# Weight conversions in paced pieces and pre-added fp32 squares in a fused decoder layer on eight cores

## The chip, the cores and the metric

The kernel runs on all 8 cores of one Trainium2 chip. Each core works on half of one of four sequences, with no exchange between cores. The metric is the device time in microseconds of the slowest core for one execution; lower is better.

## The reference, cut to what matters

One causal decoder layer over x of shape (4, 8192, 1024) in float32:

```
a = RMSNorm(x);  [u_pool | q | k | v] = a @ w_in                  # 1024 -> 4 x 512
A = per-group linear(trailing means of u_pool over 2/4/8/16 tokens, minus the token)
B = 8-head attention with QK-norm and T5 bias; each head: windows
    (128, stride 1), (512, stride 4), (2048, stride 16), combined by their softmax sums
h = x + concat(A, B) @ w_out                                      # 1024 -> 1024
y = h + relu(RMSNorm(h) @ w_up)^2 @ w_down                        # 1024 -> 4096 -> 1024
```

RMSNorm(x) needs, for every token, the mean of the squares of its 1024 features.

## The kernel before

**Work of a core.** A core owns 4096 tokens and also needs the 2048 before them. The 6144 tokens are 12 blocks of 512; blocks 4 to 11 are its own. Activations are held transposed: 128 features on the partitions, 512 tokens along the free dimension, so that a block of x is 8 feature tiles (kt).

**Three stages.** All engines walk one list of steps, written by `make_plan` in Python, each taking its own part of each step in order; semaphores tie the engines together. (1) Projection, blocks 0 to 11: each own block is 16 groups (`proj_group`), each 8 matmuls of 128x512 into one PSUM bank, then scaled by the token's 1/rms on VectorE. q and k are normalised (ScalarE square, TensorE sum, ScalarE Ln/Exp, then VectorE for q or GpSimd for k) and stored to DRAM from five buffers `zs`; v and the pooled part are stored too. (2) Attention (`attention`), 384 units; a unit is 4 score matmuls (L839), exp on ScalarE (L988), a multiplication by the bias table on VectorE (L1171) and the products with V. 24 units are a head, 48 a pair of heads, and the 8 pairs are j = 0..3 of the two 2048-token halves c = 1, 2. K, Q and V of a pair are read back from DRAM when the previous pair has freed their buffers (`pair_loads`: K at L1326, Q at L1335, V at L1345, L1355, L1356). Units before `alone` = 204 run by themselves; the others have items of stage 3 between them. (3) The output projection and the MLP (`mlp_item`): 8 matmuls per item, the weight tile of each (256 KB in bf16) fetched from DRAM just ahead into a ring of 12.

**DMA queues.** SyncE (SP) issues nearly everything, in the order of the plan: stores, loads of K, Q and V, weight tiles. A store or load that must wait stops all behind it. GpSimd (POOL) issues the loads of x (fp32 in DRAM, cast to bf16 on the way) and the weight conversions.

**Weight conversions.** `w_out`, `w_up` and `w_down` are fp32 in DRAM and are copied once, DRAM to DRAM with a cast, into bf16 copies: 18 transfers (`CONV`, L1274 to L1278), each of 128 rows of 4096 elements, 2 MB read and 1 MB written. Their places in the plan are `CONV_AT` (12 of them in blocks 4 to 11, two in odd and one in even blocks) and units 24, 48, ..., 144 of the attention (6). GpSimd waits for nothing before it issues one; only the order of its own steps holds it back, and it has no other work in the attention.

**Mean of squares of x.** Per block, ScalarE squares two feature tiles at a time (L939, `x_square`, four instructions) into a bf16 tile `xsq` of eight; TensorE sums them over the features by 8 matmuls with a matrix of ones into one bank (L774, `x_sum`); ScalarE makes 1/rms of it. The squares of block b + 1 are placed within block b.

**What a load waits for.** `emit_load` stores with each K, Q or V load the numbers that all store semaphores will have reached at the place in the plan where the load stands. All loads whose buffers are free at the start (9 of them: pair 0, and K of pair 1) stand together in block 8, after its group 5. Those of the later pairs stand in the attention, and so wait for every store of the projection.

Of the kernel before, what the change touches and what calls it, by code (L numbers as in the profile page):

```python
# [65 lines left out]
class Plan:  # L66


    def __init__(self):
        self.steps = []  # L70
        self.total = {}
        self.n = {}
        self.banks = list(range(8))
        self.zs = []
        self.ev_end = {}
        self.open = set()
# [38 lines left out]
def x_square(P, b, s, eng):  # L115
    P.add("XQ", b=b, s=s, eng=eng, n=P.bump("x_sq_" + eng))


def x_sum(P, b, sq):
# [3 lines left out]
    P.add("XO", b=b, bank=bank, use=use, sq=sq, free=P.ev_end.get(b - 2))  # L123
# [132 lines left out]
CONV_AT = {b: (2, 10) if b % 2 else (6,) for b in range(4, NBLK)}  # L256
# [3 lines left out]
def block_thunks(P, pend, b, sq_next):  # L260
# [96 lines left out]
def emit_load(P, kind, k):  # L357
    if kind == "KL":
        P.bump("kl%d" % k["slot"], 16)
        k["stores"] = {n: P.total[n] for n in ("zst0", "zst1", "zst2", "zst3", "zst4")}  # L360
    elif kind == "QL":
        P.bump("ql%d" % k["hh"], 16)
        k["stores"] = {n: P.total[n] for n in ("zst0", "zst1", "zst2", "zst3", "zst4")}
    elif kind == "VL2":
        P.bump("vl2", 32)
        k["stores"] = {n: P.total[n] for n in ("vst0", "vst1")}
    else:
        P.bump("vl1_%d" % (k["g"] + 1), 32)
        k["stores"] = {n: P.total[n] for n in ("vst0", "vst1")}
# [3 lines left out]
PROJ_SEMS = ("x_ld0 x_ld1 x_ld2 x_sq_act x_sq_pool x_on x_rs x_dg x_rt mm u_carry u_pool u_edge u_mm ust0 ust1 ust2 ust3 w_a w_b "  # L373
# [3 lines left out]
def attention(P, pend, loads, fill, conv_at, alone):  # L377
# [4 lines left out]
    for idx in range(0, n + 2, 2):  # L382
# [23 lines left out]
        for i in range(done, max(done, upto)):  # L406
# [6 lines left out]
            if s in (15, 23):  # L413
# [5 lines left out]
                for g in ((2 * half, 2 * half + 1) if hh else ()):  # L419
# [5 lines left out]
                    pend.append([1 + g % 2, ex])  # L425
            for ld in [x for x in loads if x[0] <= i + 1]:
# [94 lines left out]
def make_plan():  # L521
# [5 lines left out]
    for s in range(4):  # L527
        x_square(P, 0, s, "act")
        w_fold(P, "k", (2 * s, 2 * s + 1))
    P.add("GJ")  # L530
    P.banks = [4, 5, 6, 7, 0, 1, 2, 3]
    x_sum(P, 0, "act")
    x_column(P, 0)
    for b in range(4):
        for i, t in enumerate(block_thunks(P, pend, b, "act")):
# [5 lines left out]
    loads = [ld for c in (1, 2) for j in range(4) for ld in pair_loads(P, c, j)]  # L541
    for b in range(4, NBLK):
        for i, t in enumerate(block_thunks(P, pend, b, "act")):
# [19 lines left out]

    P.banks = [b for b in P.banks if b < 2]
# [889 lines left out]
```

## Time and profile before

| | |
|---|---|
| median of 3 runs | 1730.71 us (1721.97 to 1959.81) |
| the profiled execution | 1722.68 us, of which the span on the slowest core 1721.1 us |
| spans of the 8 cores | 1705.2 to 1721.1 us |
| TensorE / VectorE / ScalarE / GpSimd busy | 90% / 47% / 41% / 9% of the span |
| projection / attention alone / the rest | to 404 us / 404 to 613 us / 613 to 1721 us |

A row of instruction groups gives line, engine, operation, output and input, count, then busy time and mean duration. "L839" is line 839 of the kernel before. "SPq" and "POOLq" are the issuing of a DMA by SyncE and GpSimd. A DMA share of 1.0 means that all 16 DMA engines had a packet under way all the time. The granted clock (PEclk) is a share of 2.4 GHz.

### The profile page before, as it was taken

To read this page: it belongs to the slowest core of one execution; us is meant where nothing else is said; L and a number is where in the kernel's file an instruction comes from. 1 tells how busy PE (TensorE), PEld (TensorE's weight loads), DVE (VectorE), ACT (ScalarE), POOL (GpSimd) and SP (SyncE) were. 2 spreads that over 40 slices of the span, in tenths; PEclk is the share of its full clock that TensorE was granted. 3 is DMA by queue.
4 is the path that set the end of the run, shared out by engine and by line. 5 is a ranking of instruction groups with operands and counts; after the bars stand their busy time and mean duration, and the time that the engine had idled before them with its cause. 6 is when DMAs were issued, how large, how long until landed. Compare 5 with 4: busy or idle time off the path is not lost.

```text
span 1721.1 us, 31685 instructions; the slowest of 8 cores (1705.2 to 1721.1 us)
## 1 busy us (share of the span) xinstructions
PE 1544.1 (90%) x10101; PEld 804.9 (47%) x10256; DVE 810.6 (47%) x1329; ACT 697.8 (41%) x1197; POOL 147.4 (9%) x146
## 2 busy tenths in 40 slices
PE   3996999597376759999999999999999999999999
PEld 1443444244376635455555555554444444444444
DVE  2466775476377744544544554452332332333330
ACT  3655875466378724423532442341131131221220
POOL 1323442243000000000000000000000000000000
PEclk8999999898689879999999999999999999999999
DMA  9799889957967735756675765556765765756553
GB/s 181 173 185 171 128 145 192 197 116 124 118 185 219 211 93 187 216 180 201 198 221 155 240 198 155 181 178 181 214 195 169 231 181 172 227 177 184 171 159 117
DMA packets 167838, 306.57 MB, mean 178 GB/s; under 512 B 36608, under 2 KB 74624, under 8 KB 164800
## 3 DMA queue, kind: packets, MB, share of 16 engines
q1 hardware_dynamic: 161104, 272.61, 53.3%
q0 software_dynamic: 5280, 31.61, 14.3%
q8 instruction: 91, 1.49, 0.4%
q14 instruction: 67, 0.55, 0.1%
q10 hardware_dynamic: 1296, 0.31, 0.1%
HBM read 290.93 MB, written 64.01 MB: 206 GB/s over the span
## 4 chain that ended last, share of the span: by engine, by line
PE 79%; DMA 10%; SPq 3%; issue 3%; DVE 3%; ACT 2%; POOL 0%; DVEq 0%; ACTq 0%; POOLq 0%
PE ps L911 25%; PE ps L902 24%; PE ps L801 12%; PE ps L889 7%; PE ps L839 4%; DMA ksc<-arena 4%; DMA qsc<-arena 2%; PE ps L868 1%; PE ps L877 1%; DMA arena<-xT 1%; DMA arena<-vsc 1%; PE ps L774 1%; PE ps L880 1%; DMA mixs<-arena 1%; SPq L1356 1%
## 5 line engine op out<-in xcount | busy, mean ns | idle before, releaser
L911 PE MATMUL ps<-arena 128*128 128x512 bf16 x1996 | 452.3, 379 | 2.7
L902 PE MATMUL ps<-arena 128*128 128x512 bf16 x1990 | 446.4, 380 | 3.2 <-issue 0.2
L911 PEld LDWEIGHTS ps<-arena 128*128 128x128 bf16 x2048 | 199.0, 98 | 233.2 <-issue 0.6
L902 PEld LDWEIGHTS ps<-arena 128*128 128x128 bf16 x2048 | 199.0, 98 | 232.3 <-issue 2.4
L1022 ACT ACTIVATE arena<-ps 128x512 f32<-128x512 f32 x256 | 153.0, 597 | 348.6 <-PE ps L902 329.1
L1211 DVE TENSOR_TENSOR arena<-arena 128x512 bf16<-128x512 f32 x256 | 177.0, 693 | 247.9 <-ACT arena L1022 247.9
L801 PE MATMUL ps<-arena 128*128 128x512 bf16 (+1 forms) x1254 | 289.6, 380 | 4.4 <-DVE arena L1058 3.1
L988 ACT ACTIVATE arena<-ps 128x512 bf16<-128x512 f32 x384 | 203.4, 605 | 131.9 <-PE ps L839 101.2
L1171 DVE TENSOR_TENSOR arena<-arena 128x512 bf16<-128x512 bf16 x384 | 160.4, 429 | 156.3 <-ACT arena L988 89.2
L801 PEld LDWEIGHTS ps<-arena 128*128 128x128 bf16 x1280 | 124.8, 99 | 154.2 <-issue 13.4
L839 PE MATMUL ps<-arena 128*128 128x128 bf16 x1536 | 133.7, 233 | 34.4 <-DMA arena<-qsc 22.2
L1010 ACT ACTIVATE arena<-arena 128x512 f32<-128x512 f32 x64 | 40.3, 630 | 245.4 <-DVE arena L1195 206.4
L889 PE MATMUL ps<-arena 128*128 128x512 bf16 x498 | 122.0, 387 | 17.3 <-DMA arena<-mixs 14.1
L839 PEld LDWEIGHTS ps<-arena 128*128 128x128 bf16 x1536 | 106.7, 124 | 37.5 <-issue 36.5
L1195 DVE TENSOR_TENSOR arena<-ps,arena 128x512 f32<-128x512 f32 x64 | 44.2, 691 | 159.8 <-PE ps L889 159.7
L1216 DVE TENSOR_TENSOR arena<-ps,arena 128x512 f32<-128x512 f32 x64 | 44.1, 690 | 140.2 <-PE ps L911 140.2
L889 PEld LDWEIGHTS ps<-arena 128*128 128x128 bf16 x512 | 50.0, 99 | 77.3 <-issue 23.1
L1110 DVE TENSOR_TENSOR arena<-ps,arena 128x512 f32<-128x512 f32 x80 | 66.8, 838 | 27.1 <-PE ps L801 26.0
L877 PE MATMUL ps<-arena 128*128 128x64 bf16 x1024 | 47.7, 201 | 33.1 <-DMA arena<-vsc 16.0
L1252 POOL TENSOR_TENSOR arena<-arena 128x512 bf16<-128x512 f32 x48 | 65.8, 1379 | 133.5 <-ACT arena L961 102.9
L959 ACT ACTIVATE arena<-ps,small 128x512 f32<-128x512 f32 x80 | 54.5, 682 | 48.2 <-PE ps L807 26.1
L953 ACT ACTIVATE arena<-arena 128x512 bf16<-128x512 f32 x80 | 49.7, 622 | 55.4 <-DVE arena L1110 55.3
(71 smaller groups left out, 966.0 us busy)
## 6 DMA issues: line engine op xcount, KB each, us to landing
arena<-wup_bf SPq DMA_DIRECT2D x256, 256.0 KB, 3.2
arena<-wdn_bf SPq DMA_DIRECT2D x256, 256.0 KB, 2.9
arena<-xT SPq DMA_DIRECT2D x8, 2048.0 KB, 8.9
arena<-wo_bf SPq DMA_DIRECT2D x64, 256.0 KB, 3.3
out<-arena SPq DMA_DIRECT2D x64, 256.0 KB, 2.2
arena<-vsc SPq DMA_DIRECT2D x72, 192.0 KB, 5.2
arena<-vsc SPq DMA_DIRECT2D x16, 768.0 KB, 6.7
arena<-xT POOLq DMA_DIRECT2D x22, 512.0 KB, 12.3
```

The lines of the kernel that those rows point to most:

```text
L801: t = e.matmul(o, lhsT=lhsT, rhs=rhs, start=kt == 0, stop=kt == 7)
L839: t = e.matmul(o, lhsT=lhsT, rhs=rhs, start=True, stop=True)
L877: t = e.matmul(o, lhsT=lhsT, rhs=x[:, :, par, :], start=first, stop=False, skip_group_check=True)
L889: t = e.matmul(bank(k["bank"]), lhsT=wring[k["wt"] % NW][:, j, :], rhs=mixb[:, j, :], start=j == 0, stop=j == 7)
L902: t = e.matmul(bank(k["bank"]), lhsT=wring[k["wt"] % NW][:, j, :], rhs=cT[:, j, :], start=j == 0, stop=j == 7)
L911: t = e.matmul(bank(k["bank"]), lhsT=wring[k["wt"] % NW][:, j, :], rhs=ffT[:, 8 * q + j, :], start=q + j == 0, stop=q == 3 and j == 7)
L988: e.activation(out=PTr[i % 4], in_=bank(b), func=AF.Exp).then_inc(S["mb%d" % b], 1)
L1022: e.activation(out=rl[k["u"] % 2], in_=bank(k["bank"]), func=AF.Relu).then_inc(S["mb%d" % k["bank"]], 1)
L1110: e.tensor_tensor(out=o, in0=x, in1=y, op=ALU.mult).then_inc(S["mb%d" % bk], 1)
L1171: e.tensor_tensor(out=PT[i % 4].rearrange("p (a b) -> p a b", a=2), in0=PTr[i % 4].rearrange("p (a b) -> p a b", a=2), in1=bass.AP(tab.ten ...
L1211: e.tensor_tensor(out=ffT[:, k["f"], :], in0=r, in1=r, op=ALU.mult).then_inc(S["ff"], 1)
L1252: e.tensor_tensor(out=zs[z % 5].rearrange("p (a r) -> p r a", r=4), in0=r4(raw[z % 4]), in1=r4(rsqk[z % 2]), op=ALU.mult).then_inc(S["z_mu ...
```

## The change

Four edits.

1. **Conversions.** Each of the 18 transfers becomes eight of 16 rows (256 KB read, 128 KB written), 144 in all: 12 in each of blocks 4 to 11 (after groups 1, 2, 3, 5, 6, 7, 9, 10, 11, 13, 14, 15) and 48 in the attention, at every fourth unit from 8 to 196. GpSimd now waits before each until TensorE has finished the projection group just planned (`mm`), or in the attention the score matmuls just planned (`sc`).
2. **Squares of x.** ScalarE writes them in fp32 into one of two buffers of two feature tiles; VectorE adds the two tiles of a buffer into a bf16 tile of `xsum` (new step `XA`, 128x512, four per block); TensorE sums 4 tiles instead of 8. ScalarE waits for the add of two steps earlier before it overwrites a buffer, and the adds wait for TensorE's sum of the block before.
3. **Loads.** The 9 loads of block 8 are spread, one after every third group of blocks 8 and 9. Every load of half c = 1 waits only for the stores planned up to block 8, group 5; those of c = 2 for the stores planned up to unit 30.
4. **Start of the output projection.** `alone` goes from 204 to 212, and the items of stage 3 are spread over units 212 to 386 instead of 204 to 386.

```diff
-CONV_AT = {b: (2, 10) if b % 2 else (6,) for b in range(4, NBLK)}
+CONV_AT = {b: (1, 2, 3, 5, 6, 7, 9, 10, 11, 13, 14, 15) for b in range(4, NBLK)}
...
         for s in range(4):
-            put(0.25 + 0.1 * s, lambda s=s: x_square(P, b + 1, s, sq_next))
-        put(0.75, lambda: x_sum(P, b + 1, sq_next))
+            put(0.25 + 0.1 * s, lambda s=s: x_square(P, b + 1, s))
+            put(0.32 + 0.1 * s, lambda s=s: x_add(P, b + 1, s))
+        put(0.75, lambda: x_sum(P, b + 1))
...
 def convert(P):
-    i = P.count("conv")
+    n = P.count("conv")
+    i, part = n // 8, n % 8
     P.bump("conv_o" if i < 2 else "conv_u" if i < 10 else "conv_d%d" % (i - 10), 16)
-    P.add("CONV", i=i)
+    P.add("CONV", i=i, part=part, mm=P.total["mm"], sc=P.total.get("sc", 0))
...
     if kind == "KL":
         P.bump("kl%d" % k["slot"], 16)
-        k["stores"] = {n: P.total[n] for n in ("zst0", "zst1", "zst2", "zst3", "zst4")}
+        k["stores"] = {n: P.stored[k["c"]][n] for n in ("zst0", "zst1", "zst2", "zst3", "zst4")}
...
+            if i == 30:
+                P.stored[2] = dict(P.total)
...
             if b == 8 and i == 5:
                 assert not tab
-                for ld in [x for x in loads if x[0] == 0]:
-                    loads.remove(ld)
-                    emit_load(P, ld[1], ld[2])
+                P.stored[1] = dict(P.total)
+            if P.stored and i % 3 == 2 and loads[0][0] == 0:
+                ld = loads.pop(0)
+                emit_load(P, ld[1], ld[2])
...
-    fill += spread(items[:cut], 204, 386)
-    attention(P, pend, loads, fill, (24, 48, 72, 96, 120, 144), 204)
+    fill += spread(items[:cut], 212, 386)
+    attention(P, pend, loads, fill, tuple(range(8, 200, 4)), 212)
...
-                for kt in range(8):
-                    ew.wait_ge(S["x_sq_" + k["sq"]], sqbase[k["b"]] + kt // 2 + 1)
-                    t = e.matmul(bank(k["bank"]), lhsT=onesm[:], rhs=xsq[:, kt, :], start=kt == 0, stop=kt == 7)
+                for s in range(4):
+                    ew.wait_ge(S["x_add"], 4 * k["b"] + s + 1)
+                    t = e.matmul(bank(k["bank"]), lhsT=onesm[:], rhs=xsum[:, s, :], start=s == 0, stop=s == 3)
...
+                if 4 * b + s >= 2:
+                    ew.wait_ge(S["x_add"], 4 * b + s - 1)
+                e.activation(out=xsq[s % 2], in_=aT[b % 3][:, 2 * s:2 * s + 2, :], func=AF.Square).then_inc(S["x_sq"], 1)
...
+            elif kind == "XA":
+                b, s = k["b"], k["s"]
+                ew.wait_ge(S["x_sq"], 4 * b + s + 1)
+                if b:
+                    ew.wait_ge(S["x_on"], b)
+                e.tensor_tensor(out=xsum[:, s, :], in0=xsq[s % 2][:, 0, :], in1=xsq[s % 2][:, 1, :], op=ALU.add).then_inc(S["x_add"], 1)
...
             elif kind == "CONV":
-                i = k["i"]
+                ew.wait_ge(S["mm"], k["mm"])
+                if k["sc"]:
+                    ew.wait_ge(S["sc"], k["sc"])
+                i, rows = k["i"], slice(16 * k["part"], 16 * k["part"] + 16)
                 if i < 2:
-                    e.dma_start(out=wo_bf[i], in_=w_out[i]).then_inc(S["conv_o"], 16)
+                    e.dma_start(out=wo_bf[i, rows], in_=w_out[i, rows]).then_inc(S["conv_o"], 16)
...
```

## Rows read from the trace of the kernel before

**Rows 1.** Spans and clocks of the slowest and the fastest core.

```profile
core 0: 1721.1 us, clock 0.957
core 1: 1705.2 us, clock 0.963
```

**Rows 2.** The page's 40 slices: TensorE, its clock, DMA.

```profile
PE   3996999597376759999999999999999999999999
...
PEclk8999999898689879999999999999999999999999
DMA  9799889957967735756675765556765765756553
```

**Rows 3.** Stretches: each engine's busy us, clock, DMA share, GB/s.

```profile
160.00:170.00 10.00, 2.40 (x12) 0.88 (x9) 0.00 (x0) 1.00 (x2) 0.00 (x0) 0.85 0.69 141
...
215.00:258.00 43.00, 42.79 (x197) 19.43 (x199) 31.45 (x43) 31.42 (x49) 19.46 (x20) 1.00 0.89 145
...
310.00:320.00 10.00, 0.00 (x0) 0.00 (x0) 1.51 (x2) 2.26 (x3) 3.00 (x3) 0.50 0.93 287
...
460.00:470.00 10.00, 0.00 (x0) 0.00 (x0) 0.00 (x0) 0.00 (x0) 0.00 (x0) 0.50 0.98 118
...
490.00:600.00 110.00, 82.56 (x1559) 76.52 (x1557) 87.58 (x182) 92.26 (x180) 0.00 (x0) 0.92 0.67 197
...
1161.00:1204.00 43.00, 42.79 (x197) 19.51 (x200) 12.43 (x19) 5.63 (x10) 0.00 (x0) 1.00 0.62 186
```

**Rows 4.** The chain that ended last, in time: start us, us, what.

```profile
140.20 29.71 DMA ksc<-arena
...
263.05 17.84 DMA qsc<-arena
292.15 11.00 SPq L1356
305.49 9.83 DMA qsc<-arena
...
354.92 5.18 PE ps L801 x24
...
413.60 34.20 DMA ksc<-arena
...
596.85 9.82 DMA mixs<-arena
606.80 5.55 DMA arena<-mixs
```

**Rows 5.** GpSimd in order of time, its last conversions.

```profile
413.36 2.99 POOL L1278 DMA_DIRECT2D wdn_bf<-w_down  x6
```

**Rows 6.** Queues from 430 to 440 us: packets, MB, share.

```profile
q0 software_dynamic: 48, 1.05, 97.5%
q1 hardware_dynamic: 49, 0.05, 1.7%
```

**Rows 7.** Queues and POOL's issues from 172 to 280 us.

```profile
q0 software_dynamic: 1104, 8.39, 63.9%
q1 hardware_dynamic: 6660, 6.97, 24.0%
...
wup_bf<-w_up POOLq DMA_DIRECT2D x5, 1024.0 KB, 18.0
arena<-xT POOLq DMA_DIRECT2D x6, 512.0 KB, 11.3
```

**Rows 8.** Queue of SyncE from 490 to 600 us.

```profile
q1 hardware_dynamic: 14233, 21.44, 65.3%
```

**Rows 9.** Stretches of L839 alone, four matmuls to a unit.

```profile
404.00:413.00 9.00, 3.64 (x32) 2.71 (x32) 0.81 0.69 207
413.00:490.00 77.00, 21.31 (x211) 17.33 (x212) 0.70 0.95 141
490.00:600.00 110.00, 50.22 (x583) 39.69 (x581) 0.92 0.67 197
```

**Rows 10.** Single lines: count, ns min/median/max, first and last start.

```profile
L774 PE MATMUL ps<-arena,onesm x94: 379/379/634, 30.8 to 367.5; 128*128 128x512 bf16 x94
L939 ACT ACTIVATE arena<-arena x48: 1038/1040/1056, 16.8 to 359.3; 128x1024 bf16<-128x1024 bf16 x48
L1211 DVE TENSOR_TENSOR arena<-arena x256: 677/693/727, 649.9 to 1662.7; 128x512 bf16<-128x512 f32 x128
L1122 DVE SCALAR_TENSOR_TENSOR arena<-arena,small x32: 743/980/2251, 117.6 to 398.1; 128x512 bf16<-128x512 f32 x32
L1276 POOL DMA_DIRECT2D wup_bf<-w_up x8: 527/547/552, 176.5 to 348.8; - x8
```

**Rows 11.** Landing of SyncE's 256 KB weight tiles.

```profile
DMA to landing us min/median/max: 2.5/3.3/19.2
```

More of the change, by code:

```diff
@@ L112, in x_load, with x_square, x_add, x_sum @@
     P.add("XL", b=b, free_mm=P.n.get("mm_end%d" % (b - 3), 0))
-def x_square(P, b, s, eng):
-    P.add("XQ", b=b, s=s, eng=eng, n=P.bump("x_sq_" + eng))
-def x_sum(P, b, sq):
+def x_square(P, b, s):
+    P.bump("x_sq")
+    P.add("XQ", b=b, s=s)
+def x_add(P, b, s):
+    P.bump("x_add")
+    P.add("XA", b=b, s=s)
+def x_sum(P, b):
     bank, use = P.bank()
@@ L122, in x_sum @@
     P.bump("x_rs")
-    P.add("XO", b=b, bank=bank, use=use, sq=sq, free=P.ev_end.get(b - 2))
+    P.add("XO", b=b, bank=bank, use=use, free=P.ev_end.get(b - 2))
 def x_column(P, b):
@@ L359, in emit_load @@
         P.bump("kl%d" % k["slot"], 16)
[L360 removed]
+        k["stores"] = {n: P.stored[k["c"]][n] for n in ("zst0", "zst1", "zst2", "zst3", "zst4")}
     elif kind == "QL":
         P.bump("ql%d" % k["hh"], 16)
[L363 removed]
+        k["stores"] = {n: P.stored[k["c"]][n] for n in ("zst0", "zst1", "zst2", "zst3", "zst4")}
     elif kind == "VL2":
         P.bump("vl2", 32)
[L366 removed]
+        k["stores"] = {n: P.stored[k["c"]][n] for n in ("vst0", "vst1")}
     else:
         P.bump("vl1_%d" % (k["g"] + 1), 32)
[L369 removed]
+        k["stores"] = {n: P.stored[k["c"]][n] for n in ("vst0", "vst1")}
     P.add(kind, **k)
[L373 removed]
+PROJ_SEMS = ("x_ld0 x_ld1 x_ld2 x_sq x_add x_on x_rs x_dg x_rt mm u_carry u_pool u_edge u_mm ust0 ust1 ust2 ust3 w_a w_b "
              "z_sq k_bones k_rs z_mul_q z_mul_k zst0 zst1 zst2 zst3 zst4 vst0 vst1").split()
@@ L527, in make_plan @@
     for s in range(4):
-        x_square(P, 0, s, "act")
+        x_square(P, 0, s)
         w_fold(P, "k", (2 * s, 2 * s + 1))
+        x_add(P, 0, s)
     P.add("GJ")
     P.banks = [4, 5, 6, 7, 0, 1, 2, 3]
-    x_sum(P, 0, "act")
+    x_sum(P, 0)
     x_column(P, 0)
     for b in range(4):
-        for i, t in enumerate(block_thunks(P, pend, b, "act")):
+        for i, t in enumerate(block_thunks(P, pend, b)):
             t()
@@ L541, in make_plan @@
     loads = [ld for c in (1, 2) for j in range(4) for ld in pair_loads(P, c, j)]
+    loads.sort(key=lambda x: x[0])
     for b in range(4, NBLK):
-        for i, t in enumerate(block_thunks(P, pend, b, "act")):
+        for i, t in enumerate(block_thunks(P, pend, b)):
             t()
@@ L562, in joined @@
         load_mix(P, 0)
+    assert loads[0][0] > 0
     P.banks = [b for b in P.banks if b < 2]
@@ L650, in build @@
     aT = [A.take(8192).rearrange("p (k t) -> p k t", k=8) for _ in range(3)]
-    xsq = A.take(8192).rearrange("p (k t) -> p k t", k=8)
+    xsq = [A.take(4096, F32).rearrange("p (k t) -> p k t", k=2) for _ in range(2)]
     rstd = [A.take(2048, F32) for _ in range(2)]
@@ L1271, in pool @@
             elif kind == "CONV":
-                i = k["i"]
+                ew.wait_ge(S["mm"], k["mm"])
+                if k["sc"]:
+                    ew.wait_ge(S["sc"], k["sc"])
+                i, rows = k["i"], slice(16 * k["part"], 16 * k["part"] + 16)
                 if i < 2:
-                    e.dma_start(out=wo_bf[i], in_=w_out[i]).then_inc(S["conv_o"], 16)
+                    e.dma_start(out=wo_bf[i, rows], in_=w_out[i, rows]).then_inc(S["conv_o"], 16)
                 elif i < 10:
-                    e.dma_start(out=wup_bf[i - 2], in_=w_up[i - 2]).then_inc(S["conv_u"], 16)
+                    e.dma_start(out=wup_bf[i - 2, rows], in_=w_up[i - 2, rows]).then_inc(S["conv_u"], 16)
                 else:
-                    e.dma_start(out=wdn_bf[i - 10], in_=w_down[i - 10]).then_inc(S["conv_d%d" % (i - 10)], 16)
+                    e.dma_start(out=wdn_bf[i - 10, rows], in_=w_down[i - 10, rows]).then_inc(S["conv_d%d" % (i - 10)], 16)
     def sp(e):
@@ L1401, in sp @@
             ew.wait_ge(S["st%d" % i], P.total["st%d" % i])
-    sqbase = {k["b"]: k["n"] for k in P.steps if k["kind"] == "XQ" and k["s"] == 0}
     with nc.allow_non_contiguous_dma(reason="small constant loads"), nc.Block() as block:
```

30 lines of the change are left out of this document (11 added, 19 removed).

## The prediction

> **What bounds the kernel now.** The cores first: the slowest spans 1721.1 us, the fastest 1705.2, at nearly one clock [rows 1], so one cause serves all, and I work on core 0. In the 40 slices [rows 2] TensorE is full from slice 16 on (645 us), and earlier has four dips: the start, 129 to 172, 301 to 344, and 387 to 645. After the last dip nothing can be gained except by removing TensorE work: in a stretch such as 1161 to 1204 it is busy 42.79 of 43 us at clock 1.00 [rows 3]. In the dips the DMA line reads 9 or more. So the reader should look for who waits on a transfer.
>
> The chain names them [rows 4]. A store of K at 140 takes 29.7 us, and TensorE is nearly idle from 160 to 170. A store of Q at 263 takes 17.8 us, then SyncE is held 11.0 us inside the burst of loads of block 8, and another store of Q takes 9.8; TensorE does nothing from 310 to 320. The last store of K, 128 KB, takes 34.2 us from 413.6, and from 460 to 470 no engine works at all while DMA is at 0.98 [rows 3]. What fills DMA there: GpSimd issued its last six conversions together at 413 [rows 5], and from 430 to 440 the software queue moves 48 packets in 97.5% of the engines' time while SyncE's queue gets 49 packets, 0.05 MB [rows 6]. The queues thus take turns packet by packet, and the conversion's packets are 22 KB against 1 KB (1.05 MB / 48; 0.05 MB / 49). One lasts 0.975 x 160 / 48 = 3.25 us of an engine. A conversion of 1.05 MB is 48 packets, 9.7 us of all 16 engines. Every load of pair 1 in the attention waits behind that store of K, by the code's store counts.
>
> **Part 1, squares.** Removed: 4 matmuls per block on TensorE, 48 in all. A matmul of this shape takes 5.18 / 24 = 0.216 us back to back [rows 4]; L774's 379 ns is latency [rows 10]. 48 x 0.216 = 10.4 us, all in the projection, where TensorE is full between the dips. Added: 48 adds on VectorE, two fp32 inputs and bf16 out. The nearest row is L1211, 693 ns with the same types and size [rows 10]: 2.8 us per block. VectorE is busy 31.45 of 43 us in a normal stretch [rows 3], 23.3 us of a 31.9 us block (148 matmuls); with 2.8 it is 26.1 of 31.1. It is hidden by TensorE as long as VectorE stays below a block. At the upper bound of 2.25 us, the longest L1122 (two SBUF inputs, beside GpSimd) [rows 10], it would be 9.0 us, VectorE 32.3 us, and each block 1.2 us longer. I take 0.69 to 0.98 and cost nothing. L1122's spread from 743 to 2251 ns shows that such an instruction can be stretched when GpSimd works. The Trainium skill (SBUF — State Buffer, "Who interferes with whom") says that a VectorE instruction with two SBUF inputs and a GpSimd instruction that reads SBUF exclude each other, the second waiting for the first to end; by that rule the adds would sit near the 0.98 to 2.25 end, which is a friction of up to 8 x 1.2 = 10 us, inside my range. ScalarE's squares have the same 1024 elements, 1.04 us [rows 10], now with fp32 output; I price the change at nothing, between 0 and 0.1 us each, ScalarE being busy 31.4 of 43. Its new wait, for the add two steps back, stands two groups behind that add in the plan; queued behind it are the square, Ln and Exp of q and k, whose results are used two groups later. At the start the sum comes one add later: +1 us.
>
> **Part 2, conversions in the projection.** The volume is the same: 12 x 9.7 / 8 = 14.5 us of DMA per block. From 172 to 280 the software queue holds 63.9% = 69 us for 5 conversions and 3 blocks of x, so x costs (69 - 48.5) / 3 = 6.8 us a block, and SyncE's 24.0% of 108 us is 26 us, 7.7 a block [rows 7]. Sum 29 us of 31.1: DMA is nearly full but not the bound. What changes is latency. Now a store that meets a conversion meets three 22 KB packets per engine, 9.7 us, two conversions or x behind it more. Afterwards it meets one packet of 8 KB, 9.7 / 8 = 1.2 us. The five buffers of z give a store at least about five groups, 9 us, before anyone waits; 17 to 30 us break that, 5 us don't. In block 8 the 9 loads no longer stand together. They are 6 MB, which the queue moves at about 21.44 MB / 71.8 us = 0.30 MB per us [rows 8], 20 us of DMA, now over 47 us beside 29 of 31 already used. Blocks 8 and 9 are thus overbooked by about 15 us, and the software queue, with x two blocks ahead, can carry that. I keep a third: the idle time of the two dips, 13 and 20 us (43 less TensorE's busy time in the slices), goes from 33 to 7 us. Ends: 0 and 20.
>
> Added on GpSimd: 84 more issues in the projection at 0.55 us [rows 10], 10.5 per block, 5.8 us on top of 14.4 (19.46 of 43 in a normal stretch [rows 3]), so 20 of 31. Its new wait stands before the window adds and k's multiplication of the same group; these were at most one group early, and their readers (VectorE's pooled part, SyncE's store) come one or more groups later. Covered by the PSUM banks; if not, 1 us per block. For all such frictions I add 2 us.
>
> **Part 3, the attention alone.** Now it runs from 404 to 613 us. Units: (32 + 211 + 583) / 4 = 206 to 600 us [rows 9]. The 53 units from 413 to 490 take 77 us; the 146 from 490 to 600 take 110, 0.753 each. ScalarE would allow 92.26 / 146 = 0.63 [rows 3]. SyncE's queue needs 0.653 x 110 / 146 = 0.49 us of DMA per unit [rows 8], and the conversions will add 1.2 us per 4 units, 0.30. Together 0.79 per unit, more than 0.753. So the stall goes but its cause is spread, not gone: DMA becomes the floor of this stage. From unit 24 on (pair 0 is loaded ahead) 190 units x 0.79 + 24 x 0.63 = 165 us is the least; waits for V, whose buffers come free 5 us before they are needed, come on top. I take the measured 0.753 x 214 = 161 plus 4 us more at each of the three pair changes, 173. Ends: 155 (DMA shares overstate what is needed) and 195 (0.91 a unit).
>
> Then the first output item waits for the mix. The last store of c = 1 goes out at 596.85 and lands after 9.8 us, the load takes 5.6, and TensorE resumes at 613 [rows 4], 16 us later. After: the store goes out ten units before unit 214, at 369 + 204 / 214 x 173 = 534, and TensorE resumes at 550. Eight units taken out of the later, TensorE-bound stage save their TensorE time there: 82.56 / 146 = 0.57 us each [rows 3, 9], 4.5 us.
>
> **The sum.** The attention starts at 404.7 - 10.4 - 26 + 1 + 2 = 371; I write 370. It ends at 551 instead of 613, -62. The rest is 1721.1 - 613 = 1108, less 4.5. Span 551 + 1103.5 = 1654.5, plus 2 for later loads of the mix, whose place has moved, and the 1.6 us around the span: **1658 us** against 1722.7 of the profiled execution, -65 us, -3.7%. The median of before, 1730.7, is 0.5% above the profiled one and the lowest 1722.0; a change within 2% (35 us) can't be told from none.
>
> **Rivals.** (A) *The stage follows ScalarE*: SyncE's 0.49 contains waiting of packets for each other, and conversions fill gaps. 0.67 a unit is 143 us instead of 173, and no projection stall is left: 1658 - 30 - 7 + 5 (the mix then waits longer) = 1626. For it: at equal DMA share the bytes vary. Against: DMA at 0.97 to 1.06 wherever both queues are active. (B) *A piece costs 1.5 us*, as one packet alone per engine, nothing to overlap with: 12 x 1.5 + 14.5 = 32.5 us of DMA per block against 31.1, +11 over 8 blocks, and 0.375 + 0.49 = 0.87 per unit, +14, and V's loads late: 1658 + 30 = 1688. (C) *Slower than before: a piece holds its engines until it has landed.* The shortest landing of a transfer of this order is 2.5 us [rows 11]. Block: 12 x 2.5 + 14.5 = 44.5 us, +13.4 x 8 = 107; unit: 0.625 + 0.49 = 1.12, +70: 1835. It overtakes the gain from about 1.7 us a piece: 8 x (12 x 1.7 + 14.5 - 31.1) = 30 and (0.425 + 0.49 - 0.79) x 214 = 27. Against it: x's packets, (6.8 x 16) us for 288 per block, last 0.38 us for 3.6 KB, so cost follows bytes. The Trainium skill (DMA: Bandwidth & Descriptors, "Anatomy of one DMA — SWDGE (gpsimd) path") fits one GpSimd DMA at 2.0 us plus its bytes / 436 GB/s, 2.3 us for such a piece if pieces followed each other, and its section "Bandwidth" wants 1 MiB a transfer; by that rule the time would lie near (C), and no row here shows a piece that small. (D) *The burst only moves*: loads of block 8 and 9 starve beside a never empty software queue, stalls of the projection stay at 30 us and the attention takes 180: 1658 + 23 + 7 = 1688, as (B).
>
> **How the numbers follow.** Forecast 0.62; (A) 0.15; (B) and (D) together 0.17; (C) 0.03; others 0.03. Range: from (A), 1626, to (B) and (D) with the upper 8 us of frictions, 1696. Below 1688 to 1696 is faster by over 2%: forecast, (A) and a third of (B) and (D), 0.83. Within 2%: 0.13. Slower: 0.04.
>
> **What would show it.** L774 count 48. No TensorE idle in whole 10 us stretches after 170 us; stores of Q and K landing in under 12 us; 96 pieces before the attention, software packets of some 8 KB. The conversions' issues on GpSimd one per 4 units. Attention alone at 0.75 to 0.85 us a unit with DMA share near 0.9 and the longest waits on V. The first L889 at 550. From there to the end 1106 us. Wrong if: DMA share is at 1.0 in the projection with TensorE waiting (B, C), if VectorE's adds last near 2 us, or if units run at 0.67 (A).

## The result, and the profile after

The changed kernel takes 1716.13 us (median of 7 runs), the kernel before 1724.92 (7 runs); the ratio is 0.9938, 95% interval 0.9915 to 0.9962. It is faster, but by 0.6%, where 3.7% was forecast; 1716 lies outside the range of 1626 to 1696, and the change is within the 2% to which the forecast gave a chance of 0.13. In some executions of any of these kernels one die runs at a lower granted clock for part of the time; ratios leave these executions out.

First the cores, one execution (span of each from its first to its last instruction):

```profile
core 0: 1701.8 us, clock 0.959
core 5: 1714.6 us, clock 0.956
```

The slowest is now core 5. I compare core 0 with core 0 [rows 1], and where the cores differ, the mean of the eight. Three marks cut an execution: the first score matmul (L839 before, L855 after), the first matmul of the output projection (L889, L905), and the end. Means of the eight cores, us:

| | start of attention | attention alone | from the first output item to the end | span |
|---|---|---|---|---|
| before | 400.5 | 205.3 | 1107.7 | 1713.6 |
| after | 395.2 | 189.2 | 1121.4 | 1705.8 |
| difference | -5.3 | -16.1 | +13.7 | -7.8 |
| forecast | -35 | -27 | -2.5 | |

So the attention gained, though less than forecast; the projection kept nearly all of its time; and the last stage, where a small gain was forecast, lost 14 us. The answer of core 0 to the chain [rows 4], start us, us, what:

```profile
142.33 32.80 DMA ksc<-arena
...
289.33 28.24 DMA ksc<-arena
568.69 7.17 DMA mixs<-arena
575.98 6.18 DMA arena<-mixs
678.96 7.79 DMA mixs<-arena
686.87 5.26 DMA arena<-mixs
837.15 4.26 DMA mixs<-arena
841.48 5.55 DMA arena<-mixs
```

The 34 us store at 413 is gone. The slow store at 140 is still there, and in block 8 one of 28 us stands where [rows 4] has two of 18 and 10. Behind 570 stand two more pairs of a store and a load of the mix (679, 837) where the chain before had one up to 1000:

```profile
704.92 4.29 DMA mixs<-arena
709.33 5.48 DMA arena<-mixs
```

The stretches that answer to [rows 3], core 0:

```profile
170.00:180.00 10.00, 2.20 (x6) 0.91 (x7) 4.66 (x7) 2.96 (x7) 0.00 (x0) 0.50 0.57 175
...
310.00:320.00 10.00, 0.00 (x0) 0.00 (x0) 2.32 (x4) 0.51 (x1) 0.00 (x0) 0.59 0.88 201
...
413.00:490.00 77.00, 55.38 (x1013) 51.91 (x1011) 58.73 (x120) 60.95 (x120) 11.43 (x24) 0.87 0.84 181
490.00:580.00 90.00, 60.71 (x1083) 57.86 (x1079) 62.61 (x128) 66.41 (x128) 10.73 (x22) 0.85 0.92 226
```

and L855 alone, four matmuls to a unit, to be read against [rows 9]:

```profile
413.00:490.00 77.00, 34.23 (x378) 26.88 (x376) 0.87 0.84 181
490.00:580.00 90.00, 37.30 (x400) 29.84 (x400) 0.85 0.92 226
```

From 413 to 490 there are now 95 units where there were 53; from 490 on, 100 units in 90 us, 0.90 each against 0.753 [rows 9]. That is the spread of the stall: fewer long waits, every unit behind 490 us slower, DMA share 0.84 to 0.92. Who waits for it, core 0 from 399 to 580 us:

```profile
POOL wdn_bf L1296 <- PE ps L855: 131.1, 48, 11.7
...
PE ps L893 <- DMA arena<-vsc: 22.3, 3, 8.7
```

The first row is the pacing, 48 pieces; the second is TensorE waiting three times for V. Before, from 404 to 613 us, it waited less for V and once, long, for Q, and that wait is gone:

```profile
PE ps L839 <- DMA arena<-qsc: 22.2, 1, 22.2
PE ps L877 <- DMA arena<-vsc: 16.0, 4, 7.1
```

What the stores met in the projection's stalls shows in the queues at 160 to 170 us (first two lines) and at 300 to 310 us, core 0 (packets, MB, share):

```profile
q0 software_dynamic: 242, 0.99, 89.7%
q1 hardware_dynamic: 240, 0.38, 13.0%
...
q0 software_dynamic: 331, 1.28, 92.1%
q1 hardware_dynamic: 331, 0.39, 13.7%
```

The software queue's packets (x and pieces) are 3.9 to 4.1 KB now, not 22 [rows 6], but in these stretches it always has one ready, and the other queue gets one packet, of 1.2 to 1.6 KB, in turn for each. The Trainium skill (DMA: Bandwidth & Descriptors, "Queues, rings and completion order") says that a DMA engine goes round the queues that have work, packet by packet; by that rule the counts agree where both queues always have work, and here they do. SyncE is held meanwhile; its longest hold there, core 0:

```profile
290.70 11.44 SPq L1374 DMA_DIRECT2D arena<-vsc  x1
```

### The profile page after: what moved, and what is told of

The parts are those of the page before. It is cut to its first block, busy times and chain, and to the rows that moved or that the text cites. A ratio compares the mean times of both kernels' runs of the same rounds, so it can differ in the third digit from the quotient of the medians.

```text
span 1714.6 us, 32164 instructions; the slowest of 8 cores (1694.2 to 1714.6 us)
## 1 busy us (share of the span) xinstructions
PE 1552.3 (91%) x10208; PEld 804.1 (47%) x10208; DVE 856.5 (50%) x1377; ACT 699.3 (41%) x1197; POOL 210.3 (12%) x272
## 3 DMA queue, kind: packets, MB, share of 16 engines
q0 software_dynamic: 9024, 31.62, 13.7%
## 4 chain that ended last, share of the span: by engine, by line
PE 78%; DMA 10%; DVE 5%; issue 4%; ACT 2%; SPq 1%; DVEq 0%; POOL 0%; ACTq 0%; POOLq 0%
PE ps L927 25%; PE ps L918 25%; PE ps L817 10%; PE ps L905 7%; PE ps L855 5%; DMA ksc<-arena 4%; PE ps L884 2%; DMA arena<-vsc 2%; PE ps L893 2%; PE ps L896 1%; DMA mixs<-arena 1%; DMA arena<-w_in 1%; DMA arena<-mixs 1%; DMA qsc<-arena 1%; DMA arena<-xT 1%
## 5 line engine op out<-in xcount | busy, mean ns | idle before, releaser
L927 PE MATMUL ps<-arena 128*128 128x512 bf16 x2048 | 459.6, 381 | 0.0
L918 PE MATMUL ps<-arena 128*128 128x512 bf16 x2048 | 451.4, 380 | 0.0
L817 PE MATMUL ps<-arena 128*128 128x512 bf16 (+1 forms) x1280 | 293.6, 381 | 11.5 <-DVE arena L1074 11.4
L817 PEld LDWEIGHTS ps<-arena 128*128 128x128 bf16 x1280 | 124.8, 99 | 162.5 <-issue 23.9
L855 PE MATMUL ps<-arena 128*128 128x128 bf16 x1536 | 134.7, 234 | 14.7 <-ACT arena L1004 7.2
L905 PE MATMUL ps<-arena 128*128 128x512 bf16 x512 | 126.4, 393 | 18.7 <-DMA arena<-mixs 17.9
L855 PEld LDWEIGHTS ps<-arena 128*128 128x128 bf16 x1536 | 107.6, 124 | 18.6 <-issue 17.4
L905 PEld LDWEIGHTS ps<-arena 128*128 128x128 bf16 x512 | 50.7, 100 | 81.8 <-issue 27.6
L1285 POOL TENSOR_TENSOR arena<-arena 128x262 f32<-128x262 f32 (+3 forms) x48 | 59.8, 1246 | 49.0 <-DVE arena L1155 44.3
```

The lines of the kernel that those rows point to most:

```text
L817: t = e.matmul(o, lhsT=lhsT, rhs=rhs, start=kt == 0, stop=kt == 7)
L855: t = e.matmul(o, lhsT=lhsT, rhs=rhs, start=True, stop=True)
L905: t = e.matmul(bank(k["bank"]), lhsT=wring[k["wt"] % NW][:, j, :], rhs=mixb[:, j, :], start=j == 0, stop=j == 7)
L918: t = e.matmul(bank(k["bank"]), lhsT=wring[k["wt"] % NW][:, j, :], rhs=cT[:, j, :], start=j == 0, stop=j == 7)
L927: t = e.matmul(bank(k["bank"]), lhsT=wring[k["wt"] % NW][:, j, :], rhs=ffT[:, 8 * q + j, :], start=q + j == 0, stop=q == 3 and j == 7)
```

## The experiments

"Start", "alone" and "rest" are the three columns of the table above, means of the eight cores of the profiled execution. The one kernel with two traces (e16 and e18) differs between them by 4.7 us in start, 3.2 in alone and 0.2 in rest, so a difference of some 4 us in start or alone shows nothing by itself. A ratio is to the kernel before, with its 95% interval. "A block" below is the time from one block's sum of squares on TensorE (`x_sum`) to the next; "blocks 8 and 9" are the two such times that follow the sum planned in block 8.

### Each edit alone, and edit 4 undone

e3_squares_only: the kernel before with edit 2. 

> The kernel before with edit 2 alone (fp32 squares, adds on VectorE, 4 sums on TensorE). Theory: the adds fill VectorE in groups 5 to 9 of each block, the q and k chain behind them comes late, and TensorE loses in idle time what it saves in matmuls; the blocks stay at 31.9 to 32.3 us and the start costs 3 to 4 us: the time is that of before, -1 to +5 us. Rival: the friction of the changed kernel's blocks comes from GpSimd's new waits and 12 issues, which are absent here: blocks of 31.1 us and -9 us.

Ratio 0.9979 (0.9958 to 1.0000); start 397.8, alone 201.2, rest 1106.6. On core 0 the first block takes 25.2 us (before 17.6), halo blocks 15.1 (16.0), own blocks without a stall 32.2 to 32.3 (31.9). Of these only the halo blocks gained their four matmuls. GpSimd's waits are absent here, so they are not the friction.

The 2.7 us by which the start comes earlier are not what the squares save. The first block costs 6.1 us on the mean of the cores, and the block with the first stall gives back 9.8: it takes 36.0 us on six of the eight cores, and 43.6 and 46.9 on cores 0 and 1, where before all cores took 47 to 50. The conversions here are the old ones, with their full volume. On core 2 a store of K at 149 us still took 26.8 us, but VectorE, which needed its buffer, waited less; core 2 from 138 to 185 us, before and here:

```profile
DVE arena L1122 <- DMA ksc<-arena: 8.9, 1, 8.9
...
DVE arena L1142 <- DMA ksc<-arena: 3.1, 1, 3.1
```

So the first stall can go without any volume being moved, when the steps shift by a few us; what decides it on a core was not tried.

e4_conv_only: the kernel before with edit 1. 

> The kernel before with edit 1 alone (144 paced conversion pieces). Theory: the gain of the attention alone (208 to 183 us) is that of the pieces, since the last store of K then lands in about 8 us and the loads behind it go on: -20 us, with the two stalls of the projection (160 and 310 us) still there. Rival 1: the loads' waits for all stores were what held pair 1, so this alone gives -5 us. Rival 2: GpSimd's waits lengthen each block by a microsecond, 8 us of the 20 are lost.

Ratio 0.9911 (0.9875 to 0.9946); start 401.4, alone 187.1, rest 1107.6. The gain of the attention, 18 us, comes with this edit alone. Own blocks take 32.0 to 32.1 us, so GpSimd's waits cost 0.1 us a block, and both stalls stand as they were (blocks of 49.1 and 56.7 us on core 0).

e5_loads_only: the kernel before with edit 3. 

> The kernel before with edit 3 alone (loads of block 8 spread, loads wait for fewer stores). Theory: the six conversions issued together at 413 us still starve every load, and in block 8 the first K load still waits about 13 us for the store of Q issued just before it, so this gives 0 to -6 us. Rival: the waits for all stores were the cause, -15 us or more.

Ratio 0.9972 (0.9928 to 1.0017), which does not tell it from the kernel before; in the profiled execution, start 390.2, alone 200.9. That start is 10 us earlier, 8 of them in blocks 8 and 9, on a projection without pieces and adds, which I had not expected.

e2_start_204: the changed kernel with edit 4 undone.

```diff
-    fill += spread(items[:cut], 212, 386)
-    attention(P, pend, loads, fill, tuple(range(8, 200, 4)), 212)
+    fill += spread(items[:cut], 204, 386)
+    attention(P, pend, loads, fill, tuple(range(8, 200, 4)), 204)
```

> The changed kernel with edit 4 undone (stage 3 starts at unit 204, as before). Theory: the 11 us lost on core 0 after the first output item (1119.4 against 1108.1 us from the first L889 to the end) come from the new spread, which puts the loads of the mix of blocks 1 and 2 of the MLP right behind output stores of the attention just planned; undone, that stretch is 1108 to 1110 us, the wait for the first mix grows by 5, and the time falls by 5 to 8 us against the changed kernel (ratio to before about 0.990). Rival: the loss comes from the attention being ahead of or behind the MLP items for another reason (the stretch stays at 1119), and the time stays or rises by 3 us.

Ratio 0.9863 (0.9827 to 0.9899); start 392.4, alone 188.5, rest 1108.7. Edit 4 costs 13 us of the rest and saves nothing elsewhere that is clear of the scatter.

### Where edit 4's loss sits

e6_mix_waits: loads of the mix of blocks 1 to 3 wait for c = 1's output stores alone.

```diff
+    if B < 4 and hasattr(P, "half_y"):      # totals once output store 15 is planned
+        stores.update({n: P.half_y[n] for n in ("yst0", "yst1")})
```

> The changed kernel, start at unit 212 kept, but the loads of the mix of MLP blocks 1 to 3 wait only for the attention output stores of half c = 1 (all they read), not for those of c = 2 planned so far. Theory: the 14 us that the stretch after the first output item gained against before (mean of the cores 1121.4 against 1107.7) are waits of TensorE for a mix load held behind an output store of c = 2 planned just ahead of it, so the stretch returns to 1105 to 1110 us and the ratio to before falls from 0.994 to about 0.986. Rival: the denser spread of the items itself costs this; the stretch stays near 1120.

Ratio 0.9901 (0.9867 to 0.9934); rest 1114.9, half of the way back. The store is gone from the chain of core 0, the load is not:

```profile
677.50 8.90 DMA arena<-mixs
831.95 6.42 DMA arena<-mixs
```

e12_mix_early: e6, and the load 20 items earlier in SyncE's order.

```diff
-        if B < 7 and m == 28:
+        if B < 7 and m == (8 if B < 3 else 28):
             load_mix(P, B + 1)
```

> The kernel of e6_mix_waits (start at unit 212), with the loads of the mix of MLP blocks 1 to 3 placed 20 items earlier on SyncE. Theory: what e6 left, 6 us above before, is that the load stands in SyncE's order behind an output store that waits for the attention; 20 items earlier it is landed before it is needed, and the stretch after the first output item falls from 1115 to 1100 to 1107 us, ratio to before about 0.985. Rival: the rest is the density of the items, the stretch stays at 1112 or above.

Ratio 0.9763 (0.9700 to 0.9826); start 391.9, alone 187.6, rest 1104.2, below before, at the same spread from unit 212. So the density of the items costs nothing. The loss was the order on SyncE: the new spread put two loads of the mix right behind output stores that wait for the attention.

### The projection's stalls

e7_early_count: start at 204, store count taken after group 2 of block 8.

```diff
+            if b == 8 and i == 2:
+                P.stored[1] = dict(P.total)
             if b == 8 and i == 5:
                 assert not tab
-                P.stored[1] = dict(P.total)
...
```

> Start at unit 204, and the count of stores that the loads of c = 1 wait for is taken after group 2 of block 8 instead of group 5, so that the first K load no longer waits for the store of Q of block 8 issued just ahead of it. Theory: SyncE's hold of about 13 us before that load is what makes the stall of blocks 8 to 9 (8 to 17 us of TensorE); without it the attention starts 8 to 12 us earlier than at 392.4 (mean of the cores), ratio to before about 0.981. Rival: the stall comes from the volume, 6 MB of loads beside x, the pieces and the stores; SyncE is then held a little later instead, the attention starts within 3 us of 392 and the ratio stays at 0.986.

Ratio 0.9871 (0.9816 to 0.9925); start 389.9 against 392.4, within the scatter. But the edit did not take the wait away. Core 0, the store of Q and the first K load behind it, in e2 and here:

```profile
263.17 0.32 SPq L1323 DMA_DIRECT2D qsc<-arena  x1
274.92 0.32 SPq L1344 DMA_DIRECT2D arena<-ksc  x1
...
268.47 0.32 SPq L1324 DMA_DIRECT2D qsc<-arena  x1
280.80 0.32 SPq L1345 DMA_DIRECT2D arena<-ksc  x1
```

The wait is 9.8 to 12.6 us on the eight cores here, against 11.4 to 13.6 in e2. In e2 on core 0, 10.6 us of it are for the stores of K of the block before, which the earlier count still includes, and 0.5 for the store of Q. So this run decides nothing between wait and volume.

e9_folds_first: start at 204; in block 0 the v folds ahead of the adds, and the adds of block 0 itself one step later.

```diff
-        put(0.4, lambda: w_fold(P, "v", range(8)))
+        put(0.0, lambda: w_fold(P, "v", range(8)))
...
```

> Start at unit 204, and in block 0 VectorE folds w_in's v part before the adds of block 1's squares, the adds of block 0 one step later. Theory: the first block grew from 17.9 to 21 to 26 us (between the sums of blocks 0 and 1 on TensorE) because the add of block 1 waits for x on VectorE ahead of the folds that TensorE needs; put behind, it is 18 us again and the time falls by 4 to 7 us (ratio 0.983). Rival: the folds are slow for another reason (0.68 us each instead of 0.41 in the changed kernel) and the first block stays over 21 us.

Ratio 0.9808 (0.9772 to 0.9843); start 385.3. The first block is 18.6 us (core 0) instead of 21 to 27. VectorE, core 0, in the changed kernel:

```profile
38.31 0.69 DVE L1081 TENSOR_TENSOR arena<-arena 128x512 bf16<-128x512 f32 x1 [3.73 <-ACT arena L955]
...
39.53 5.42 DVE L1074 TENSOR_SCALAR arena<-arena,small 128x512 bf16<-128x512 f32 x8
```

and in e9_folds_first:

```profile
34.21 3.25 DVE L1076 TENSOR_SCALAR arena<-arena,small 128x512 bf16<-128x512 f32 x8
```

The add of block 1 waited 3.73 us on VectorE for ScalarE's square, which waited for x, with the eight folds that TensorE needed queued behind it. This wait I had not followed.

e8_conv_in_attention: e9 with all 144 pieces in the attention, two per second unit. 

> The kernel of e9_folds_first with no conversion in the projection: all 144 pieces stand in the attention, two at every second unit from 8 to 150. It measures what the conversions' volume costs at either place. Theory: the two stalls of the projection (the block of 47 to 50 us and 10 to 16 us in blocks 8 and 9) come from the volume of DMA there, in which the conversions are half; without them the stalls shrink to under 5 us together and the attention starts at 360 to 365 us instead of 385 (mean of the cores). In the attention DMA is the floor: 96 more pieces of about 1 us of all engines each lengthen it by 80 to 100 us, from 187 to 270 to 285. Rival 1: the stalls stay (they come from the table loads, the K, Q and V loads and the stores alone) and the start is within 5 us of 385. Rival 2: DMA is not the floor of the attention, and it grows by less than 50 us.

Ratio 1.0337 (1.0271 to 1.0402); start 370.9, alone 301.9, rest 1109.5. Two prices in one run. In the projection the block with the first stall takes 36.0 us on most cores instead of 44 to 50, and blocks 8 and 9 take 32.2 each. Cores 6 and 7 ran the projection at a lower granted clock (core 6: 0.80 from 100 to 200 us); on cores 0 to 5 the start is 366.0 us against 384.5 in e9, so the 96 pieces cost 18.5 us there. In the attention they cost 114.5 us, 1.19 each, which is the price forecast for a piece (1.2), and shows DMA as the floor of that stage. Its queues from 470 to 560 us, core 0:

```profile
q0 software_dynamic: 1672, 6.83, 65.8%
q1 hardware_dynamic: 4312, 7.46, 32.0%
```

Together 98% of all engines' time from 470 to 560 us; 0.658 x 90 us for 52 pieces (6.83 MB of 0.131) is 1.1 us a piece.

e13_loads_wide: e9 with the nine loads after every fifth group, blocks 8 to 11.

```diff
-            if P.stored and i % 3 == 2 and loads[0][0] == 0:
+            if P.stored and i % 5 == 4 and loads[0][0] == 0:
```

> The kernel of e9_folds_first with the nine loads one after every fifth group, over blocks 8 to 11, the last two of which load no x, instead of after every third in blocks 8 and 9. Theory: the remaining stall there is volume, so it falls by at least 5 us of about 10 (attention starts at 375 to 380). Rival: it is the first K load and what it waits for, so nothing changes.

Ratio 0.9752 (0.9698 to 0.9806); start 380.9, 4.4 us earlier, just short of the 5 expected and within the scatter of one trace; blocks 8 and 9 together are 4.0 us shorter. Two things changed in them: less volume, and SyncE's wait ahead of the first K load, which is 10.0 to 13.9 us in e9 and 0.4 to 0.5 here. The run does not tell them apart, so its rival is not excluded.

### Why the squares gained nothing

e10_adds_late: start at 204; squares and adds after groups 9 to 13, the sum after 14. 

> Start at unit 204, and in blocks 4 to 10 the squares and adds stand after groups 9 to 13 instead of 4 to 9, the sum after group 14. Theory: a block takes 32.2 us instead of 31.1 because the adds meet the windows' and q's work on VectorE in groups 5 to 9, where it has no gap; moved, a block takes 31.1 to 31.5 us and the attention starts 5 to 7 us earlier. Rival: VectorE is not what costs this (GpSimd's waits are) and the blocks stay at 32.2 us; a second rival is that the sum comes too late and the next block's first group waits for 1/rms, 33 us.

Ratio 0.9911 (0.9865 to 0.9957), slower than e2: the own blocks take 34.5 us where the clock is undisturbed, and up to 38.8 on cores 0, 1, 4 and 5, at a lower granted clock (core 0: 0.81 from 200 to 300 us). The time fits the second rival, harder than priced (33): with the sum that late, the next block waits for 1/rms. The wait itself was not followed in the trace. The run says nothing on VectorE's load.

e11_adds_early: e9 with squares after groups 0 to 3, adds after 1 to 4. 

> The kernel of e9_folds_first with the squares of the next block after groups 0 to 3 and the adds after groups 1 to 4 of blocks 4 to 10, the sum where it was. Theory: VectorE has no gap from group 5 on, which makes a block 32.2 us instead of 31.1; earlier there is room, and a block takes 31.1 to 31.6 us: the attention starts 4 to 7 us earlier than at 385. Rival: GpSimd's part is what delays q and k, the blocks stay at 32.2 us or more.

Ratio 0.9789 (0.9743 to 0.9835); start 386.9, blocks of 32.4 to 32.7 us. An earlier place of the adds gains nothing; the theory of a gap-free VectorE in groups 5 to 9 alone fell.

e15_half_sum: e9 with bf16 squares, no adds, and 4 of the 8 matmuls. It leaves half of the squares out of the mean.

```diff
-                for kt in range(8):
+                for kt in range(0, 8, 2):
                     ew.wait_ge(S["x_sq"], 4 * k["b"] + kt // 2 + 1)
```

> The kernel of e9_folds_first with the squares in bf16 as before, no adds on VectorE, and TensorE summing only every second feature tile, 4 matmuls: half of the squares are left out of the mean. Theory: the adds on VectorE delay q and k by their mere length, so without them a block takes 31.1 us, and the attention starts 6 to 10 us earlier than at 385. Rival: four matmuls fewer give nothing even so, since something else sets the block at 32.1 us.

Ratio 0.9804 (0.9750 to 0.9859); start 382.3, and the blocks are 31.2 us, close to what the count of matmuls gives (31.1). With pieces and GpSimd's waits in place, the adds, with ScalarE's waits for them, make the difference of 1.0 us; the fp32 output of the squares does not, as they take 1.04 us in either kernel. But the start is only 3.0 us earlier than in e9, where 6 to 10 were expected, and the ratio is that of e9: blocks 8 and 9 are together 3.1 us longer (75.1 against 72.0). What the blocks saved, the stall took back in part. Three blocks of core 0 in each kernel (TensorE, its weight loads, VectorE, ScalarE, GpSimd): before,

```profile
180.90:276.90 96.00, 95.53 (x436) 43.44 (x444) 66.45 (x90) 72.70 (x111) 41.51 (x40) 1.00 0.91 147
```

after,

```profile
185.90:283.10 97.20, 94.80 (x434) 42.17 (x433) 80.58 (x105) 71.97 (x111) 58.15 (x73) 1.00 0.86 152
```

and in e15_half_sum:

```profile
171.70:265.30 93.60, 93.60 (x434) 42.23 (x433) 72.00 (x93) 72.15 (x112) 57.33 (x73) 1.00 0.89 156
```

VectorE works 22.2, 26.9 and 24.0 us a block. It is never the longest engine, but the square and sum of q and k go VectorE, ScalarE, TensorE, and TensorE reaches the sum before ScalarE is done. Core 0 of the changed kernel, one such place in each block (the bracket is TensorE's idle time ahead); the same three blocks before and in e15 have no such wait:

```profile
216.71 0.38 PE L823 MATMUL ps<-arena,bones 128*128 128x512 bf16 x1 [0.72 <-ACT arena L969]
248.97 0.38 PE L823 MATMUL ps<-arena,bones 128*128 128x512 bf16 x1 [0.72 <-ACT arena L969]
```

The remaining 0.3 to 0.4 us of each block I have not traced.

### Cut or pace, and the account as a whole

e14_no_wait: e9 without GpSimd's new waits.

```diff
-                ew.wait_ge(S["mm"], k["mm"])
-                if k["sc"]:
-                    ew.wait_ge(S["sc"], k["sc"])
```

> The kernel of e9_folds_first with the pieces of 16 rows, but without GpSimd's new waits. Theory: in the attention GpSimd then issues all 48 pieces in about 25 us from the end of the projection on; the queues take turns by packet, now 4 KB against 1 KB, so the other queue is starved for some 50 us, less hard than with packets of 22 KB: the attention alone is 195 to 203 us instead of 187, between before (205) and paced. The projection is unchanged within 3 us (start 382 to 388). Rival: the cut alone does it, 185 to 190 us.

The granted clock was 0.92 to 0.94 on cores 0 to 3, so cores 4 to 7 (0.96 to 0.97) alone are compared, and there is no ratio: alone 206.6 before, 200.2 here, 189.9 in e9; start 381.7 against 386.6. GpSimd issues the 48 pieces in one go (core 5):

```profile
380.11 23.19 POOL L1295 DMA_DIRECT2D wdn_bf<-w_down  x48
```

So the pacing is worth about 10 us of the attention. What is left, 6 us, need not be the cut's: this kernel also has edits 2 and 3, and e3 and e5, with uncut conversions, take 201.2 and 201.4 on the same cores. In the projection the waits give nothing.

e17_all_fixes: e9, e12 and e13 together, start at 212. 

> The changed kernel (start at unit 212) with the repairs of e9, e12 and e13 together: folds first, loads after every fifth group, mix loads early and with fewer waits. Theory: the gains add up, start of the attention 381, alone 186, the rest 1104: spans of 1671 on the mean, ratio to before 0.970 to 0.974. Rival: they overlap, and it is no faster than e13 (0.975).

Ratio 0.9770 (0.9733 to 0.9807); start 381.0, alone 190.2, rest 1104.0. The theory's 0.970 to 0.974 was missed, and by the ratio the rival fits: no faster than e13, though the intervals overlap. With the mix loads repaired, a start at 212 takes 3 us from the rest; the stage before is 4 longer, which is within its scatter.

e16_conv_placed: e17 with the pieces where DMA has room.

```diff
-CONV_AT = {b: (1, 2, 3, 5, 6, 7, 9, 10, 11, 13, 14, 15) for b in range(4, NBLK)}
+CONV_N = {4: 6, 5: 8, 6: 16, 7: 16, 8: 8, 9: 10, 10: 20, 11: 20}
+CONV_AT = {b: tuple(16 * i // n for i in range(n)) for b, n in CONV_N.items()}
...
-    attention(P, pend, loads, fill, tuple(range(8, 200, 4)), 212)
+    attention(P, pend, loads, fill, tuple((8 + 56 * i // 10) // 2 * 2 for i in range(40)), 212)
```

> The kernel of e17_all_fixes with the pieces placed by room on DMA: 6, 8, 16, 16, 8, 10, 20, 20 in blocks 4 to 11 (104), the other 40 over units 8 to 226 instead of 48 over 8 to 196. Theory: a piece costs 1.2 us where DMA is the floor (114.5 us for 96 in e8) and nothing in the blocks without x and in stage 3; 11 fewer in the attention alone are worth 10 to 13 us there, and lighter blocks 4, 5, 8 and 9 another 5: ratio 0.960 to 0.966. Rival: blocks 10 and 11 then stall themselves, or the attention does not shorten since the waits for V set it; ratio as e17.

Start 384.6, alone 179.8, rest 1103.8; there is no ratio, and the same kernel ran again:

e18_conv_placed_again. 

> The kernel of e16_conv_placed once more, for an interval of its ratio, since only two of its executions could be compared (1683 and 1677 us beside 1720 to 1726). Theory: ratio to before 0.970 to 0.976, with the attention alone at 178 to 183 us against 190 in e17. Rival: the attention's gain of 10 us is scatter of one execution, and the alone stage is again at 187 or more.

1675.53 us, ratio 0.9706 (0.9662 to 0.9750); start 379.9, alone 176.7, rest 1103.6. The attention gave 13.5 us against e17, a little over the 10 to 13 of e16's theory; the projection gave 1.1 instead of 5, so the 0.960 to 0.966 was missed. The block with the first stall is down to 36 to 38 us and blocks 8 and 9 take 32.2, but on four of the eight cores one or both of the two blocks before them now take 35 to 40. This version beats both kernels.

## Why the prediction was wrong

**The failed steps are three; in order of what they cost against the forecast: part 2 with part 1 (30 us), the rest (16), and the attention (11 on the mean, 2 on core 0).** Of the first 30 us, by the means of the cores, some 14 are stalls that stayed, 5 the first block, and 10 the matmuls that own blocks did not win.

*Part 2, the stalls of the projection.* "33 to 7 us" failed. On the mean of the cores the first stalled block went from 48.1 to 48.4 us, and what blocks 8 and 9 and the one before them take above a block without a stall went from 23 to 10 (core 0: 47.8 to 49.9, and 57.1 to 45.7). The pieces have no part in the gain of blocks 8 and 9, since e4 has both stalls whole; the spread of the loads does (e5). The price of a piece was right (1.2 forecast, 1.19 in e8), though it went in 32 packets of 4.1 KB, two to an engine, not in one of 8 KB. The step that failed is "What changes is latency": that a store would meet one packet of 1.2 us and no longer outlast the 9 us that the five buffers give. It rested on "29 us of 31.1, nearly full but not the bound", and on the software queue carrying 15 us of overbooking. In block 4 the loads of the bias tables (6 x 512 KB, 10 us at the forecast's rate) come on top of 29, and in blocks 8 and 9 the 20 us of K, Q and V. A queue that is late always has a packet ready, and then the other queue, with the stores of q and k, gets one small packet per turn, as the counts above show. Smaller packets make a turn shorter and more of them: a store still took 33 and 28 us. e8 took the volume away and both stalls went, so they need it. It is not all that decides: e3 has no first stall on six cores at full volume, and why not stays open. For blocks 8 and 9, the part of SyncE's wait ahead of the first K load stays open: e7 did not remove it, and e13 removed it together with volume. I had the starving queue as rival (D), at 1688 us, with (B) at 0.17; its mechanism is what happened, and the rest step came on top.

*Part 1, the squares.* Saved 10.4 us by the forecast. By e3 the start is 2.7 us earlier, but only because the first stall shrank; the blocks themselves saved nothing. The halo blocks gained nearly as forecast (0.8 to 0.9 each). The friction per own block, priced at nothing with 1.2 as the upper bound, is 1.1 us: e15 gives 1.0 of it to the adds and the waits that come with them. The rule I weighed, that an instruction with two SBUF inputs and GpSimd shut each other out (Trainium skill, SBUF — State Buffer, "Who interferes with whom"), would have stretched the adds to 0.98 us and more. Over the whole stage the common add has its plain length and single ones are far over it; core 0:

```profile
L1081 DVE TENSOR_TENSOR arena<-arena x48: 671/688/1775, 19.0 to 358.0; 128x512 bf16<-128x512 f32 x48
```

In the three own blocks above, where GpSimd works, the 12 adds take 10.7 us, 0.89 each: within the 0.69 to 0.98 that I took, and below where I had put them by that rule. What failed is not their length but "hidden by TensorE as long as VectorE stays below a block": the sum over a block hides them, the chain of q and k does not. At the start I added 1 us for one late add; the add's wait for x, with TensorE's weight folds queued behind, cost 7 (first block 17.6 to 23.9 us on core 0; e9 gives it back).

*The rest.* 2.5 us were to be saved and 13.7 were lost. "Plus 2 for later loads of the mix, whose place has moved" was the step: I named the place and didn't follow what stands ahead of it on SyncE. e6, with fewer waits, gives back half, e12, with the load earlier in the order, all.

*Part 3, the attention.* DMA as the floor held, and 173 plus the wait, 181 us, was forecast where core 0 took 183.3. That closeness is in part luck: I added 12 us for waits for V and core 0 had 22.3, so the rest of its time was below my 161. The mean of the cores took 189.2, with 26 us of waits for V. The gain came with the pieces (e4, 18 us), while the store counts and loads alone gave 4, no more than the scatter (e5). Against rival (A) I wrote that DMA stands at 0.97 to 1.06 wherever both queues are active; [rows 7] have both active at 0.88 from 172 to 280 us, so that was too strong. The 534 for the last store starts from 369 where the sum has 370, which is 1 us.

## What to carry to other kernels

Before a burst is spread, add up each stretch's DMA time, not the average's: where the stretch was already full, the pieces moved no stall (e4), and what helped was to move volume to where there is room (e8, e18). When steps are shifted in an order that one queue walks, list for every load what now stands just ahead of it and waits. An instruction that fits into an engine's busy share can still delay a chain that passes through that engine, and where it waits for data, everything queued behind it waits too. When an experiment is to remove a wait, see in its trace that the wait is gone before its time is read (e7).

## What the runs showed of the hardware

A GpSimd conversion of 16 rows went out in packets of 4.1 KB (e8: 6.83 MB in 1672), one of 128 rows in packets of 22 KB [rows 6]. A conversion that writes 131 KB cost 1.19 us of all DMA engines where DMA was full (e8), not 2 or more: from the Trainium skill's fit for one such DMA (DMA: Bandwidth & Descriptors, "Anatomy of one DMA — SWDGE (gpsimd) path"), an estimate would be 2.3 us, and where transfers overlap the measurement decides. SyncE was held for 11.4 and 15.7 us in the issue of a single load of V (changed kernel, e2, core 0), and every store planned behind it waited. Eight folds of 128x512 on VectorE took 3.25 us in e9 and 5.42 in the changed kernel; what stretched them was not tried.
